# Eight-token pages in a four-slot ring for the cache compression of a hybrid decoder step

## The diff under test

The ring `raw` has four slots of eight tokens in place of two slots of sixteen, in the same memory. Each page is loaded by two requests of 32 KB, one for each half of its tokens; the four page numbers are read from the table again for the second half. A half waits for the transposes of the same half of turn `t-2`, and the wait of turn 1 for turn 0 is gone. TensorE waits for the pages at `j` = 0 and at `j` = 4.

```diff
-    s_psp, s_pool = [[k.sem(f"s_c_{x}{j}") for j in range(2)] for x in ("psp", "pool")]
+    s_psp, s_pool = [[k.sem(f"s_c_{x}{j}") for j in range(4)] for x in ("psp", "pool")]
...
-        raw = k.sb("raw", [P, 2, 4, STRIDE, P], ctx=ctx)
+        raw = k.sb("raw", [P, 4, 4, STRIDE // 2, P], ctx=ctx)
...
             kv, b = t // B, t % B
-            if t == 1:
-                eng.wait_ge(s_psp[0], 64 * len(MINE[ET.SP]))
-                eng.wait_ge(s_pool[0], 64 * len(MINE[ET.Pool]))
-            if t >= 2:
-                eng.wait_ge(s_tr, 2 * NJ * (t - 1))
-            for q4 in MINE[et]:
-                at = nc.values_load_multi_w_load_instructions(pt[0:1, b * NPAGES + 4 * q4:b * NPAGES + 4 * q4 + 4], engines=(et,),
-                                                              min_val=0, max_val=POOL - 1)[1]
-                for n in range(4):
-                    nt, q = q4 // 4, 4 * (q4 % 4) + n
-                    eng.dma_start(raw[8 * q:8 * q + 8, t % 2, nt], pages[bass.ds(at[n], 1), :, :, P * kv:P * kv + P]
-                                  .rearrange("o n s c -> (o n) s c")).then_inc(sem[t % 2], 16)
+            for half in range(2):
+                slot = (2 * t + half) % 4
+                if t >= 2:
+                    eng.wait_ge(s_tr, 2 * NJ * (t - 2) + NJ * (half + 1))
+                for q4 in MINE[et]:
+                    at = nc.values_load_multi_w_load_instructions(pt[0:1, b * NPAGES + 4 * q4:b * NPAGES + 4 * q4 + 4], engines=(et,),
+                                                                  min_val=0, max_val=POOL - 1)[1]
+                    for n in range(4):
+                        nt, q = q4 // 4, 4 * (q4 % 4) + n
+                        eng.dma_start(raw[8 * q:8 * q + 8, slot, nt], pages[bass.ds(at[n], 1), :, 8 * half:8 * half + 8, P * kv:P * kv + P]
+                                      .rearrange("o n s c -> (o n) s c")).then_inc(sem[slot], 16)
...
-                    if j == 0 and odd == 0:
-                        pe.wait_ge(s_psp[t % 2], 64 * len(MINE[ET.SP]) * (t // 2 + 1))
-                        pe.wait_ge(s_pool[t % 2], 64 * len(MINE[ET.Pool]) * (t // 2 + 1))
+                    slot = (2 * t + j // 4) % 4
+                    if j % 4 == 0 and odd == 0:
+                        pe.wait_ge(s_psp[slot], 64 * len(MINE[ET.SP]) * (t // 2 + 1))
+                        pe.wait_ge(s_pool[slot], 64 * len(MINE[ET.Pool]) * (t // 2 + 1))
                     for nt in range(4):
-                        mm = pe.transpose(k.bank[6 + odd][:, P * nt:P * nt + P], raw[:, t % 2, nt, 2 * j + odd, :], k.ident[:, :])
+                        mm = pe.transpose(k.bank[6 + odd][:, P * nt:P * nt + P], raw[:, slot, nt, 2 * (j % 4) + odd, :], k.ident[:, :])
```

## The computation

```python
def compress(kv, pe, w1, w2):
    b, t = kv.shape[:2]
    r = CMP_BLOCK // CMP_STRIDE
    n_c = (t - CMP_BLOCK) // CMP_STRIDE + 1
    pieces = kv[:, :(n_c + r - 1) * CMP_STRIDE].reshape(b, n_c + r - 1, CMP_STRIDE, NSA_KV_HEADS, HEAD_DIM)
    ...
    hid = sum(jnp.einsum('bncgd,cdf->bngf', pieces[:, p:p + n_c] + pe_r[p][:, None, :], w1_r[p]) for p in range(r))
    return jnp.einsum('bngf,fd->bngd', jax.nn.gelu(hid), w2)
...
    past = kv_pages[page_table]
    full = jnp.concatenate([past, kv_a[:, :, :4].astype(past.dtype)], axis=1)
    kc, vc, cend = compress_kv(full[:, :, 0], full[:, :, 1], p)
```

## The kernel as it stood

| what | value |
|---|---|
| time, median of 3 runs (lowest to highest) | 3842.44 us (3826.22 to 3875.04) |
| the profiled execution: its own time, its span | 3819.09 us, 3817.5 us |
| PE, DVE, ACT, POOL busy, share of the span | 82%, 39%, 29%, 14% |
| L236, page requests on POOL | 640, 380.9 us busy, idle 493.2 us before them |
| L278, transposes of the pages on PE | 142.9 us busy, 79.9 us idle until a page landed |
| granted TensorE clock, whole span | 0.862 |

### Its profile

One profiled execution on the slowest core, in us unless ns is written; L12 is line 12 of the kernel. 1 busy time (PEld: TensorE's weight loads), 2 busy tenths in 40 slices (PEclk: granted clock), 3 DMA queues, 4 the chain that ended last, 5 costly groups with the idle time before them and its releaser, 6 DMA issues. The chain is left out here.

```text
span 3817.5 us, 49348 instructions
## 1 busy us (share of the span) xinstructions
PE 3147.8 (82%) x16580; PEld 2609.0 (68%) x16580; DVE 1483.0 (39%) x3346; ACT 1095.0 (29%) x1953; POOL 529.7 (14%) x819
## 2 busy tenths in 40 slices
PE   4598879999599446969999724789988599999996
PEld 4376667777365435647777512688878599999995
DVE  3254555555401451015555411131122544444445
ACT  3376657676200220014434200021110411111112
POOL 4244434441000000000000066100000000000000
PEclk9799989999798656978888855599999799999998
DMA  9578766772400004040000122041113211111111
GB/s 116 92 131 128 129 115 125 131 130 59 182 22 6 17 25 166 1 140 12 6 11 6 45 66 92 22 111 44 44 67 111 62 38 49 49 38 60 33 33 45
DMA packets 250418, 263.40 MB, mean 69 GB/s; under 512 B 48362, under 2 KB 203486, under 8 KB 249352
## 3 DMA queue, kind: packets, MB, share of 16 engines
q1 hardware_dynamic: 188814, 159.88, 15.7%
q0 software_dynamic: 37376, 59.36, 8.5%
q10 hardware_dynamic: 24058, 42.18, 5.6%
HBM read 232.71 MB, written 32.48 MB: 69 GB/s over the span
## 5 line engine op out<-in xcount | busy, mean ns | idle before, releaser
L236 POOL DMA_DIRECT2D raw<-in_cache_nsa_kv x640 | 380.9, 595 | 493.2 <-issue 462.4
L2040 PE MATMUL bank<-u2H,fwiH 128*128 128x344 f32 x1056 | 338.3, 320 | 38.4 <-DVE fwiL L2416 38.4
L397 ACT ACTIVATE cy<-bank 64x512 f32<-64x512 f32 x512 | 303.0, 592 | 162.7 <-PE bank L278 154.3
L2040 PE MATMUL bank<-u2H,fwiL 128*128 128x344 f32 x1056 | 337.8, 320 | 0.0
L2040 PE MATMUL bank<-u2L,fwiH 128*128 128x344 f32 x1056 | 337.6, 320 | 0.0
L2040 PE MATMUL bank<-cxH,cwH 128*128 128x512 f32 x768 | 328.2, 427 | 2.8 <-DVE cxL L510 2.8
L2040 PE MATMUL bank<-cxL,cwH 128*128 128x512 f32 x768 | 308.2, 401 | 0.0
L2040 PE MATMUL bank<-cxH,cwL 128*128 128x512 f32 x768 | 307.5, 400 | 0.0
L2040 PEld LDWEIGHTS bank<-u2H,fwiH 128*128 128x128 f32 x1056 | 199.5, 189 | 38.9 <-issue 38.9
L278 PE MATMUL bank<-ident,raw 128*128 128x128 f32 x1024 | 142.9, 285 | 81.6 <-DMA raw<-in_cache_nsa_kv 79.9
L2040 PEld LDWEIGHTS bank<-u2H,fwiL 128*128 128x128 f32 x1056 | 199.1, 189 | 0.0
(11 more groups left out here) (459 smaller groups left out, 6055.8 us busy)
## 6 DMA issues: line engine op xcount, KB each, us to landing
raw<-in_cache_nsa_kv POOLq DMA_DIRECT2D x640, 64.0 KB
raw<-in_cache_nsa_kv SPq DMA_DIRECT2D x384, 64.0 KB
wada<-in_w_ada ACTq DMA_DIRECT2D x12, 2048.0 KB, 26.7
fwi<-in_w_ffn_in SPq DMA_DIRECT2D x44, 512.0 KB, 3.8
fwo<-in_w_ffn_out SPq DMA_DIRECT2D x22, 512.0 KB
gwg<-in_w_in SPq DMA_DIRECT2D x20, 512.0 KB, 3.9
wada<-in_w_ada_final ACTq DMA_DIRECT2D x4, 2048.0 KB, 22.1
mw<-in_w_in SPq DMA_DIRECT2D x3, 2048.0 KB, 16.0
```

What stands on the lines that cost most here:

```text
L236: eng.dma_start(raw[8 * q:8 * q + 8, t % 2, nt], pages[bass.ds(at[n], 1), :, :, P * kv:P * kv + P] .rearrange("o n s c -> (o n) s c")).the ...
L397: ins = act.activation(y[HD * odd:HD * odd + HD, kk % 3, 0:2, g, 0:HP], k.bank[6 + odd][HD * g:HD * g + HD, :].rearrange("p (i r) -> p r i ...
L2040: mm = pe.matmul(out, a[x], b[y], start=start and n == 0, stop=stop and n == 2)
```

## On the chip

The kernel now needs 10.3% more time.

The changed kernel takes 4226.09 us (median of 10 runs, 4212.37 to 4234.4) against 3839.45 us before, a ratio of 1.1034 with a 95% interval of 1.0991 to 1.1077. It is slower by 10%. The ratio is taken over the fast executions alone, and so is not quite the quotient of the two medians (1.1007).

The account below looks back on a forecast made before the run. GpSimd's issuing was to bound the first stage: 16 turns from 4.8 us end at 1221 to 1277 us, plus 60 us, 320 to 375 us more than before. Forecast 4185 us, range 4080 to 4230.

Parts of the forecast that it names:

- The pace setter: First stage: GpSimd's issuing, 76 to 79.5 us a turn, was to be waited for every turn, above TensorE's 45.9 us.
- The cost per request: GpSimd's page requests in the first stage: cost is mostly per request, so a half-size one takes 555 to 594 ns.
- The counter-case: First stage: half requests cost GpSimd 0.3 us, a turn 55 us, kernel near 3830 us; within 2% had chance 0.06.
- the length of a turn of issuing: GpSimd in the first stage: twenty groups a turn at 3.8 to 3.95 us each, 76 to 79.5 us a turn.
- The end of the stage: First stage behind the last issue: 60 us in place of about 85, with only half a turn left to transpose.
- What the change took away: First stage: turn 1's wait for turn 0 and coarser slot release, part of 79.9 us, gain hidden behind longer issuing.

## Review

### Why the prediction was right in kind and short in size

**The pace setter was named rightly.** The forecast was that GpSimd's doubled requests, not TensorE, would set the pace of the first stage, the cache compression in its 16 turns. With nothing but the split of the issuers moved, from 40 and 24 pages a turn on GpSimd and SyncE to 32 and 32, the kernel took 3957.5 us in place of 4226.1. With the two requests per page put alone into the old two-slot ring it took 4243.3 us. So the main cause of the loss is shown: 1,280 requests and 320 readings of four page numbers on GpSimd, where there were 640 and 160, take 81.5 us a turn (4.7 to 1309.4 us in 16 turns) where TensorE needs 45.9 us at full pace. The first stage ends at 1364.2 us in place of 961.7, and the rest of the program is the same within 4.4 us.

**The cost per request was read rightly from other requests.** A request of half the size was put at 555 to 594 ns, because two gathers of 64 and 128 rows, issued by GpSimd in a later stage, took nearly the same (911 and 953 ns). It measured 561 ns, against 594 for the full one. The repeated readings matter as much: with the numbers read once for both halves and all requests kept, the kernel took 4025.3 us, so that about half of the loss was gone. The counter-case, that a half request would cost GpSimd half and the change come out about even, fell with the 561 ns.

**The step that failed is the length of a turn of issuing.** A group is four requests and the reading ahead of them. The prediction multiplied the plain spacing of two neighbouring groups, 3.8 to 3.95 us, by twenty and put a turn at 76 to 79.5 us (twenty times 3.95 is 79.0; 79.5 is nearer to twice the 39.7 us of a turn before). The plain spacing was right (3.92 us), but the turn measured 81.5 us, 4.08 us a group. Every few groups GpSimd loses another 0.3 or 1.0 us; over 320 groups that is 0.16 us each, about 51 us. It could have been read before: there, ten groups took 39.7 us from the first request to the last, a span with only nine readings in it; with the tenth (1.38 us) it is 41.1 us, or 4.11 us a group. Twenty such groups in 16 turns, from 4.8 us on, end at 1320 us, near the 1309 us measured; the prediction's sum ended at 1221 to 1277. In the changed kernel's trace the longer breaks come every 40 requests, one for each half of a turn (30 of them, some 31 us in all). What causes them wasn't tried and stays open.

**The end of the stage** was put at 60 us behind the last issue and was 54.8 us. That took a little back. In all, the first stage was forecast to grow by 320 to 375 us and grew by 402.6. For the kernel the forecast was 343 us more by the medians (4185 against 3842.4) and the measured difference is 387 us (4226.1 against 3839.5).

**What the change took away was small.** The wait of turn 1 for turn 0, removed alone from the kernel before, is worth 0.3 to 0.5% (medians 3833.9 against 3844.5 us, ratio 0.9946). The finer slots, with that wait gone, shorten the end by 22 us (54.8 us behind the last issue, against 76.9 with halves in two slots). The four-slot ring was no burden here.

**A lowered clock comes with the loss and does not make it.** The mean granted TensorE clock in the stage fell from 0.93 to 0.81, between the levels of 1.2 and 2.4 GHz, and the same 4,170 matmuls took 852 us in place of 799. But TensorE stands still for 482.6 us in that stage until pages land, where it was 79.9, and GpSimd, with no gap over 2.9 us, hardly waits for it. So up to the last issue those 53 us are hidden behind GpSimd's issuing.

**Issuing and moving are two things in the trace.** A request of the changed kernel is busy on GpSimd for 0.56 us and lands 2.4 us after its issue. The Trainium skill, "Perfetto Trace Analysis", section "DMA Instruction — SWDGE (GPSIMD)", says that the recorded span of a GpSimd transfer ends when its descriptors are written, not when the data has moved; the trace agrees. Moving a fifth of GpSimd's requests to SyncE gave back 268.6 us. The Trainium skill, "Perfetto Trace Analysis", section "DMA Optimizations", says that where the issuing engine is full of such spans, spreading transfers over other issuers may help; the run agrees. The Trainium skill, in the same section, also says that splitting transfers may help where the DMA engines are mostly idle; they were busy for 0.70 of the stage before, so this case does not test that.

### What to carry to other kernels

Before a transfer is split, count what the issuing engine pays for each request and for the address it must read, and set the issuing time of a turn beside the time of the engine that now sets the pace; here 41.1 us, the reading ahead of each group included, stood beside the 45.9 us of TensorE's shortest turn, so there was no room for a second request. Take the issuing time from a whole turn of the trace, not from the spacing of two neighbours. If a split is wanted, give the extra requests to the issuer with room, and read each address once for all the requests that use it. Here an even share alone was not enough: with 32 pages a turn each, GpSimd issued for 65.1 us and SyncE for 58.0 us a turn, both above TensorE's 45.9, and the kernel stayed 3% slower than before. The even share and the single reading together were not run.

### What the runs showed that was not expected

Halving a request hardly changed its cost on GpSimd and more than halved it on SyncE. In the kernel before, SyncE's requests of the same 64 KB (min/median/max ns):

```profile
L236 SPq DMA_DIRECT2D raw<-in_cache_nsa_kv x384: 669/716/7649, 4.2 to 880.9; - x192
```

They take 277/278 ns for 32 KB in the changed kernel, while GpSimd goes from 594 to 561 ns. Why SyncE's fall so far was not tried: the DMA engines were also less busy there (0.32 of the stage in place of 0.70). The gain per request is not the gain per page, since the readings stay: with an even share SyncE took 58.0 us for the 64 requests of a turn, 3.6 us a group of four, where GpSimd's plain group took 3.92. Still, the division of pages that suited whole requests left SyncE waiting 494.5 us for slots with halves, where it was 71.2 before. Also, the time became steadier: ten runs of the changed kernel lie within 22 us (4212.4 to 4234.4), where those before lie within 82 us (3793.2 to 3875.0). The reason was not tried.
